# Attention by pairs of heads in native fp32, and a rearranged routing chain, in a two-block fp32 network on one core

## What was changed

**Heads by pairs.** q, k and v stay fp32, without parts. Two heads (k = 0, 1 in the code) share 128 partitions: q and k of the one are in partitions 0 to 63, of the other in 64 to 127. A row's scores are two native fp32 matmuls for each 512 keys, the one on rows 0 to 63 of the array, the other on rows 64 to 127, each into its own PSUM banks. Values are two native fp32 matmuls a block, on columns 0 to 63 and 64 to 127 of the array, into the two halves of one bank; they follow one block behind the transposes (before: two). A block is now turned for both heads: DVE copies the first head's tile out of PSUM, ACT the second's. The two-part low/add steps go, and the gate is a DVE product out of PSUM. The sums are spread into a PSUM bank of the values' pair.

**Order.** Six pairs of 12 blocks. In the second half's eight blocks (512 columns five times, then 384, 256, 128) stand the next pair's rows 0 to 3 (ahead of blocks 0 to 3) and 4 to 6 (ahead of blocks 5 to 7); row 7 stands ahead of the first block of the next pair (first half: 512, 384, 256, 128). The first pair has its rows 0 to 3 ahead of everything and 4 to 7 with its first four blocks; the last pair has no rows beside its second half. DVE does a row's maximum of the first head, then the block's copy, then the maximum of the second head; ACT copies, then does both Exps. Scores of row 0 and of rows 4 to 7 wait until both maxima of the row before are done; of the other rows until the one before that.

**Routing.** score(NT-2) stands ahead of turn(NT-1); three memsets go from DVE to POOL; the counts are fp32r matmuls, those that DVE needs first in front; the shift of a token to its extra block is added for each expert and token (256 columns) ahead of the selection, not after it.

```diff
-    def load_qk(self, engine, h, half, q_dram, k_dram):
-        b, hp, at = h % 2, h // 2, slice(HD * (h % 2), HD * (h % 2) + HD)
...
+    def load_qk(self, engine, hp, q_dram, k_dram):
+        b = hp % 2
+        engine.dma_start(self.qk[b][:, 0, :], q_dram[hp]).then_inc(self.qk_in[b], 16)
+        engine.dma_start(self.qk[b][:, 1, :], k_dram[hp]).then_inc(self.qk_in[b], 16)
...
-                    nc.scalar.activation(qk_hi[:, g % 2, :, :], pt[:, g % 2, :].rearrange("p (j n) -> p j n", j=4),
-                                         ACT.Copy).then_inc(rot_hi, 1)
+                    nc.scalar.activation(qk_sb[:, g % 2, :, :], pt[:, g % 2, :].rearrange("p (j n) -> p j n", j=4),
+                                         ACT.Copy).then_inc(rot_kept, 1)
...
+        for a in range(HALF):
+            yield "rows", a
+        for hp in range(PAIRS):
             for j in range(HALF):
+                if hp == 0:
+                    yield "rows", HALF + j
+                elif j == 0:
+                    yield "rows", NT * hp + NT - 1
+                yield "block", PER * hp + j
+            yield "sums", 2 * hp
             for j in range(NT):
+                if hp + 1 < PAIRS and j != HALF:
+                    yield "rows", NT * (hp + 1) + (j if j < HALF else j - 1)
+                yield "block", PER * hp + HALF + j
+                if j == HALF - 1:
+                    yield "sums", 2 * hp + 1
...
-                    if kind == "block":
-                        if ends(n - 5) is not None and ends(n - 5) // 2 % 2 == 1:
-                            gate(ends(n - 5))
-                        h, r = divmod(n, 12)
-                        if r in (9, 11) and 1 <= h <= 8:
-                            m = 2 * (h - 1) + (r == 11)
-                            next_weights.prepare(pool, m, m + 1)
+                    if kind == "block" and n % 4 == 1 and n < 64:
+                        next_weights.prepare(pool, n // 4, n // 4 + 1)
...
                 def scores(i):
+                    if i >= 1:
+                        pe.wait_ge(maxed, 2 * i if a == 0 or a >= HALF else 2 * (i - 1))
+                    for u in range(0, (a + 1) * P, BANK):
+                        for k in range(2):
+                            at, end = slice(HD * k, HD * k + HD), min(u + BANK, (a + 1) * P)
+                            ins = pe.matmul(bank_of(i, k)[:, u:end], qk[hp % 2][at, 0, a * P:(a + 1) * P],
+                                            qk[hp % 2][at, 1, u:end], start=True, stop=True)
                     ins.then_inc(scored, 1)
...
+                def turn(n, k):
+                    hp, half, j = block_at(n)
+                    if j == 0 and k == 0:
+                        pe.wait_ge(expd, 2 * rows_before(n))
+                    if n >= 1:
+                        pe.wait_ge(kept[k], n)
...
+                    for k in range(2):
+                        pe.wait_ge(kept[k], n + 1)
+                        ins = pe.matmul(ps_o[HD * k:HD * (k + 1), half, at:], vs[:, hp % 2, j, HD * k:HD * (k + 1)],
+                                        pT[:, n % RING, k, at:], start=(j == 0), stop=(j == HALF * half + HALF - 1))
+                    ins.then_inc(summed, 1)
...
+                    else:
+                        turn(n, 0)
+                        turn(n, 1)
+                        if n >= 1:
+                            values(n - 1)
...
+                    nc.vector.tensor_copy(pT[:, n % RING, 0, at:], ps_t[:, 0, at:]).then_inc(kept[0], 1)
+
+                def gate(d):
+                    dve.wait_ge(scaled, d + 1)
+                    dve.wait_ge(summed, PER * (d // 2) + (NT + HALF if d % 2 else HALF))
+                    nc.vector.tensor_tensor(columns(d), ps_o[:, d % 2, :], columns(d), ALU.mult).then_inc(gated, 1)
...
+                    nc.scalar.activation(pT[:, n % RING, 1, at:], ps_t[:, 1, at:], ACT.Copy).then_inc(kept[1], 1)
...
+                if router:
+                    score(NT - 2)
                 turn(NT - 1)
                 if ahead:
                     run_ahead(pe, next_weights, Halves(cols, hT_lo), banks, steps[at:])
                 if router:
-                    score(NT - 2)
                     score(NT - 1)
...
+            nc.gpsimd.memset(fresh[:, :, 1:NT], 1.0).then_inc(filled, 1)
+            nc.gpsimd.memset(fresh[:, :, 0:1], 0.0).then_inc(filled, 1)
+            nc.gpsimd.memset(d2[:, 0, :, 1, :].bitcast(F32), 0.0).then_inc(filled, 1)
             nc.gpsimd.memset(xg[:, :, :], 0.0).then_inc(cleared, 1)
...
-            pe.matmul(pk[:, 0, :, :], c.const("before"), oh[:, :, :], start=True, stop=True)
-            pe.matmul(pn[:, 0, :, :], c.const("ones"), oh[:, :, :], start=True, stop=True).then_inc(ranked, 1)
+            pe.matmul(pn[:, 0, :, :], every[:, :], oh[:, :, :], start=True, stop=True).then_inc(ranked, 1)
+            pe.matmul(pk[:, 0, :, :], earlier[:, :], oh[:, :, :], start=True, stop=True).then_inc(ranked, 1)
...
+            step(V.scalar_tensor_tensor(over[:, :, :], seen[:, :, :], float(P),
+                                        move[:, :].unsqueeze(2).to_broadcast([P, NE, NT]), ALU.is_ge, ALU.mult))
+            step(V.tensor_tensor(seen[:, :, :], seen[:, :, :], over[:, :, :], ALU.add))
...
-            step(V.tensor_reduce(over[:, :, :], wide[:, :, :, :], AX, ALU.add))
-            step(V.scalar_tensor_tensor(over[:, :, :], rank[:, :, :], float(P), over[:, :, :], ALU.is_ge, ALU.mult))
-            step(V.scalar_tensor_tensor(rank[:, :, :], idx12[:, :, :], float(P), rank[:, :, :], ALU.mult, ALU.add))
-            step(V.tensor_tensor(dest_f[:, :, :], rank[:, :, :], over[:, :, :], ALU.add))
+            step(V.scalar_tensor_tensor(dest_f[:, :, :], idx12[:, :, :], float(P), rank[:, :, :], ALU.mult, ALU.add))
```

More of the change, by code:

```diff
@@ L753, in items @@
-        for n in range(BLOCKS, BLOCKS + 6):
-            yield "block", n
-    turns = [(kind, n) for kind, n in items() if kind == "sums" or (kind == "block" and n < BLOCKS)]
-    turn_at = {item: m for m, item in enumerate(turns)}
-    def turns_of_blocks(n):
-        return turn_at["block", n - 1] + 1 if n else 0
+                if hp == 0:
[3 more added lines that the diff above has]
+                yield "block", PER * hp + j
@@ L963, in _ @@
-                    late = n if kind == "block" and n < BLOCKS else None
-                    if kind == "block" and n % 24 in (16, 22):
-                        invert(n // 24 * 2 + (n % 24 == 22))
-                    if kind == "block" and ends(n - 4) is not None:
-                        add(ends(n - 4))
+                    if kind == "rows":
+                        if late is not None:
+                            maxes(late, 1)
+                        maxes(n, 0)
+                        late = n
@@ new lines, in _ @@
+                    if kind == "block":
+                        hp, half, j = block_at(n)
+                        if late is not None and late < rows_before(n):
+                            maxes(late, 1)
+                            late = None
+                        keep(n)
+                        if late is not None:
+                            maxes(late, 1)
+                            late = None
+                        if j == 0:
+                            invert(2 * hp + half)
+                        if j == 2 and n > 2:
+                            gate(2 * hp + half - 1)
@@ L969, in _ @@
+                gate(2 * PAIRS - 1)
             @block.scalar
@@ L1001, in _ @@
                 late = None
                 for kind, n in items():
-                    if late is not None:
+                    if late is not None and (kind == "rows" or kind == "block" and late < rows_before(n)):
                         exps(late)
-                    late = n if kind == "row" else None
+                        late = None
+                    if kind == "rows":
+                        late = n
                     if kind == "sums":
                         keep_scales(n)
-                    if kind == "block" and n < BLOCKS:
-                        keep_hi(n)
@@ L1010, in _ @@
-                    if kind == "block" and ends(n - 3) is not None:
-                        keep_low(ends(n - 3))
+                    if kind == "block":
+                        keep(n)
+                        if late is not None:
+                            exps(late)
+                            late = None
 def out_weights(c, stack, tag, w):
```

355 lines of the change are left out of this document (117 added, 238 removed).

## The computation

```python
q = rope(q.reshape(B, S, N_ATTN_HEADS, HEAD_DIM), pos)
k = rope(k.reshape(B, S, N_ATTN_HEADS, HEAD_DIM), pos)
for window, dilation in ((128, 1), (512, 4), (2048, 16)):
    o_i, lse_i = dilated_window_attn(q, k, v, window, dilation)
mix_w = jax.nn.softmax(jnp.stack(lses, axis=0), axis=0)
o = jnp.sum(mix_w[..., None] * jnp.stack(outs, axis=0), axis=0)
attn_out = o.reshape(B, S, ATTN_WIDTH) * jax.nn.silu(g_attn)
```

```python
g_idx = jnp.argmax(g_logits, axis=-1)
top_v, top_i = lax.top_k(e_in_group, MOE_TOPK)
padded = (counts + MOE_BLOCK - 1) // MOE_BLOCK * MOE_BLOCK
dest_sorted = pstarts[e_sorted] + jnp.arange(A) - starts[e_sorted]
```

## The kernel as it stood

| | us |
|---|---|
| median of 3 runs | 2678.65 |
| lowest and highest | 2678.36, 2679.41 |
| the profiled execution | 2681.12 |
| its span in the trace | 2679.3 |
| PE busy (share of the span) | 2510.7 (94%) |
| DVE, ACT, POOL busy | 1329.3, 1184.7, 611.8 |
| granted TensorE clock, mean | 0.977 |

### Its profile

The page is one execution under the profiler, slowest core; times in us unless marked ns, Lnnn a source line. Parts: engine busy times, 40 slices in busy tenths (PEclk is TensorE's granted clock), DMA queues, the critical chain, the costliest instruction groups (busy, mean ns, idle before and its releaser), DMA issues. The chain is left out here.

```text
span 2679.3 us, 30512 instructions
## 1 busy us (share of the span) xinstructions
PE 2510.7 (94%) x11960; PEld 2055.7 (77%) x11960; DVE 1329.3 (50%) x1712; ACT 1184.7 (44%) x1708; POOL 611.8 (23%) x504
## 2 busy tenths in 40 slices
PE   7999998889999999999998999999977999999993
PEld 6888876667787888878887877885766888888882
DVE  6530317773304121126442943005138888888886
ACT  4212227773332122214232732234225777877773
POOL 0312302323212122332220751254100111111100
PEclk9999999999999999999999999999988999999996
DMA  5433135623311121132324732351546999999986
GB/s 184 152 119 118 52 82 135 157 72 112 116 48 50 45 106 67 59 115 77 113 70 174 267 126 89 128 178 39 171 163 236 380 371 376 395 375 375 380 359 234
DMA packets 169911, 459.97 MB, mean 172 GB/s; under 512 B 18056, under 2 KB 85864, under 8 KB 157096
## 3 DMA queue, kind: packets, MB, share of 16 engines
q1 hardware_dynamic: 105808, 389.96, 40.1%
q10 hardware_dynamic: 51176, 40.94, 4.7%
q0 software_dynamic: 12784, 27.11, 2.9%
HBM read 393.43 MB, written 82.35 MB: 178 GB/s over the span
## 5 line engine op out<-in xcount | busy, mean ns | idle before, releaser
L2880 DVE TENSOR_TENSOR ex_w_lo<-ex_w,ex_w_hi 128x2048 fp32r<-128x2048 f32 x198 | 448.0, 2290 | 73.1 <-ACT ex_w_hi L2819 71.2
L2819 ACT ACTIVATE ex_w_hi<-ex_w 128x2048 fp32r<-128x2048 f32 x198 | 379.0, 1915 | 20.6 <-PE ex_pb L2750 13.7
L220 POOL TENSOR_TENSOR p_w_lo<-w_raw,p_w_hi 128x512 fp32r<-128x512 f32 (+1 forms) x146 | 192.2, 1347 | 626.4 <-ACT p_w_hi L248 593.3
L220 POOL TENSOR_TENSOR p_w_lo_rest<-w_raw,p_w_hi_rest 128x512 fp32r<-128x512 f32 x88 | 118.0, 1373 | 256.3 <-ACT p_w_hi_rest L248 256.3
L273 PE MATMUL p_ps<-p_w_hi,hT_hi 128*128 128x512 f32 (+1 forms) x320 | 121.2, 379 | 0.0
L275 PE MATMUL p_ps<-p_w_hi,hT_lo 128*128 128x512 f32 (+1 forms) x320 | 118.8, 371 | 0.0
L274 PE MATMUL p_ps<-p_w_lo,hT_hi 128*128 128x512 f32 (+1 forms) x320 | 118.6, 371 | 0.0
L248 ACT ACTIVATE p_w_hi<-w_raw 128x512 fp32r<-128x512 f32 (+1 forms) x133 | 74.2, 599 | 98.3 <-PE mix_ps_rest L275 49.6
L2519 POOL DMA_INDIRECT ex_x<-xn_rows,slot_token x33 | 33.5, 1016 | 349.2 <-PE ex_px L2724 323.7
L273 PE MATMUL ex_py<-ex_w_hi,ex_hT_hi 128*128 128x512 f32 x264 | 107.3, 406 | 1.9 <-DVE ex_hT_lo L2889 1.9
L273 PE MATMUL o_ps<-o_w_hi,o_m_hi 128*128 128x512 f32 x256 | 102.4, 400 | 7.0 <-DVE split_cols L1252 7.0
(11 more groups left out here) (513 smaller groups left out, 6564.0 us busy)
## 6 DMA issues: line engine op xcount, KB each, us to landing
ex_w<-w SPq DMA_DIRECT2D x99, 2048.0 KB, 13.9
w_raw<-w_in SPq DMA_DIRECT2D x42, 1024.0 KB, 5.3
w_raw<-w_out SPq DMA_DIRECT2D x8, 1024.0 KB, 7.9
x_rows<-o_x SPq DMA_DIRECT2D x16, 512.0 KB, 2.6
qk_columns<-ml_qk_first ACTq DMA_DIRECT2D x16, 512.0 KB, 3.2
w_raw<-w_xkv SPq DMA_DIRECT2D x8, 1024.0 KB, 6.3
att_first<-k_columns SPq DMA_DIRECT2D x24, 256.0 KB, 7.2
att_v<-v_rows SPq DMA_DIRECT2D x12, 512.0 KB, 4.1
```

The costliest lines, as they stand in the source:

```text
L220: emit(self.lo(n)[:, 0:w], self.half(n // (KC // 2), w)[:, n % (KC // 2), :], self.hi(n)[:, 0:w].bitcast(F32), ALU.subtract).then_inc(self ...
L2819: nc.scalar.activation(w_hi[:, n % RING, :], raw_half(n), ACT.Copy).then_inc(hi_done, 1)
L2880: nc.vector.tensor_tensor(w_lo[:, n % RING, :], raw_half(n), w_hi[:, n % RING, :].bitcast(F32), ALU.subtract).then_inc(down_lo if m == "w2 ...
```

## Expected

PE bounds the projection and experts; attention is a ring of engines waiting for each other, and routing fills none. Span 2679.3 - 19.1 (attention) - 4.9 (routing) = 2655.3, so 2655 us reported; own range 2643 to 2668, chance 0.62.

## Timing with the edit

New time over old: 0.9922, so faster.

The median of four timed runs of the changed kernel is 2658.42 us (2656.27 to 2660.69), against 2679.03 for the kernel before: a ratio of 0.9922, 95% interval 0.9905 to 0.9940, 20.6 us less where 24.0 were forecast. The time lies within the forecast's own range, 3.4 us from its 2655. Its steps did less well than its sum, and the errors went both ways.

A forecast was written before the change was run, and what follows sets the result against it.

The forecast's parts named there:

- both heads stream at once: Attention's scores and values: two heads' matmuls take the time of one, 0.86 us for 512 columns, not 1.72.
- the second rival: Attention: overlap only between neighbours in order, so a lone pair of calls costs three records; 2686 us, chance 0.08.
- the clock's part: Attention: a rival had PE's pauses in long rows lower the clock, doubling PE's own stretches; 2750 us, chance 0.04.
- The hand schedule: Attention followed through the new order: first pair 46.4 us, four middle pairs 33.3 each, last 24.2.
- The price of a switch: Attention on PE: each change between full array, 64 rows and 64 columns costs 0.09 us; bounds nothing to 0.16.
- PE's own stretch: Attention, rows 0 to 3 of the next pair with five blocks, where PE is last: 12.4 us with 15 switches.
- hand sum of 203.8: Attention's six pairs added up: 46.4 + 4 x 33.3 + 24.2 us, before any allowance.
- The 3.0 us of allowance: Attention: 0.5 us a pair added for what a hand schedule leaves out, giving 206.8 us against 225.9.
- DVE's copy: Attention: DVE's copy out of PSUM replaces its subtraction; 0.60 us taken for 512 columns, upper bound 0.69.
- The score's move: Before routing: score(NT-2) ahead of turn(NT-1) ends the router's scores 2.1 us earlier.
- POOL does them in time that it waits: Routing: three memsets leave DVE, saving 0.87 us, and cost nothing on POOL.
- The projection: Stage before attention: dropping low parts and their stores costed at nothing, as PE's stream covers them; 0 to 1.4 us gain.

## Looking back

### Why the prediction came out as it did

**That both heads stream at once: right**, for the 64-row form too, which no row of before showed; nor does a lone pair of calls cost a third record, as the second rival had it, with 1.13 us for four. That was the step on which the sign hung: with it taken away the kernel is slower than before by 2.3%, the clock's part included.

**The hand schedule: right in its mechanism.** The first pair, up to scores(7) of the second, takes 46.8 us (46.4 forecast), the first half with its sums 8.72 + 0.98 = 9.7 (9.5), rows 4 to 6 11.5 (11.4). The two runs that changed DVE's and ACT's order show by their effect that these stretches are the loops that the schedule followed. A pair was 34.6 us instead of 33.3. In the first pair the nearness is luck: the second half's first turn (408.76) comes 22.4 us after attention's start where 23.2 stood (23.0 and 0.2 for the scores ahead of it), and from there it takes 24.4 where the other 23.2 stood. Two sums of the prediction are not right by its own terms. A middle pair's first half is 9.5 in its list, not the 9.9 that it takes off for the first pair, which would have been 46.8 so; and the bounds of its own range add up to 2642 and 2672, not 2643 and 2668.

**The price of a switch: mis-sized**, and it is most of the 1.3 us that a pair took more than forecast: 0.7 in PE's own stretch and 0.2 in the first half. PE's own stretch took 13.36 us instead of 12.4. The streams in it are the forecast's 0.21 + 0.43 + 0.64 + 0.86 + 4.4 + 3.65 + 0.88 = 11.07, and 14 switches (the forecast counted 15) at 0.148 are 2.07; 0.22 is left. The 0.09 came from one place, 494.08 in the earlier trace rows, and only from start to start; the bound, a whole tail of 0.16, was the better value. The prediction cited the rule of the Trainium skill, TensorEngine Tiling (Array Packing) (Tiling Modes, Key Properties), that a change of mode drains the engine, and set it aside for that one row; the 0.148 of these runs agrees with the drain. With 0.148 at 19 switches in six pairs the hand sum of 203.8 becomes 203.8 + 19 x 0.058 x 6 = 210.4, against the 210.5 of the profile without a fall of the clock. By pairs it fits less well: 1.1 us each, where 0.4 came in the first, 1.3 in each of the middle four and 1.2 in the last. The 3.0 us of allowance were less than half of the 6.7 that they had to cover.

**DVE's copy: at its bound.** 512 columns took 0.69 us, like the subtraction, not 0.60:

```profile
452.05 0.69 DVE L857 COPY att_pT<-att_ps_t 128x512 f32<-128x512 f32 x1
```

It cost nothing that shows. From scores(7) to the turn behind ACT's second copy there are 474.49 - 467.78 = 6.71 us, where 6.8 were forecast. The 0.2 of the first half comes behind that turn, 2.99 us instead of 2.7: three switches, and sums of 0.98 instead of 0.88.

**Routing: one saving lost where it was costed at nothing.** The score's move gave 2.05 us (2.1 forecast), the memsets 0.87, the counts 2.85 - 1.84 = 1.0 (from the addition of the choices, 2005.13 before and 1981.53 after, to the scan), the shorter end of the chain 4.37 - 3.42 = 0.95 (from the sum of ranks and counts, rt_seen, to the conversion of the destinations, 2010.50 to 2014.87 before and 1985.88 to 1989.30 after). "POOL does them in time that it waits" left out that the memsets push POOL's long one 1.1 us back, beside a DVE instruction that then waits for it: 1.0 lost, shown by the run that moved it.

**The projection: not nothing.** Attention starts 1.1 to 2.7 us earlier in all eight profiles with the new projection. Two pauses of PE ahead of transposes that wait for DVE, 0.15 and 0.48 us at 44.94 and 59.29 of the kernel before, are gone. From the norm's third transposes (24.22 before, 23.64 after) to attention's first matmul there are 364.3 us in both profiles with the old projection and 362.8 to 363.0 in the eight with the new one: 1.4 to 1.6 less. The bound of 1.4 was about right, the value of nothing wrong. The rest lies ahead of those transposes, which start at 22.95 to 24.64 us in the eight: the projection's matmuls of 512 columns go from 0.63 to 0.39 us there, at a moment that differs from run to run.

**Behind attention** 3.2 us went that no step named. The stages from the output projection's first matmul to the last turn but one take 1366.2 us in both profiles with the old attention and 1362.4 to 1365.5 in the eight with the new one, so at least 0.7 comes with it. PE is idle longer just ahead of that stage with the old attention, 4.6 us in both profiles against 2.6 in the eight; before, then after:

```profile
616.32 0.77 PE L273 MATMUL o_ps<-o_w_hi,o_m_hi 128*128 128x512 f32 x1 [4.61 <-DVE split_cols L1252]
```

```profile
598.67 0.47 PE L273 MATMUL o_ps<-o_w_hi,o_m_hi 128*128 128x512 f32 x1 [2.61 <-DVE split_cols L1163]
```

In the 4 us from that matmul on the clock is 0.50 in both profiles with the old attention and 0.57 to 1.00 in the others, in the 4 us behind them 0.86 and 0.87 against 0.92 to 1.00. That the longer idle brings the lower clock is argued; no run changes the idle alone.

So 3.7 us too much in attention and 0.9 in the routing's chain stood against 5.4 ahead of and behind attention and 0.7 in the last turn, none of them counted in the sum. Of these, 0.6 ahead of attention, up to 2.5 behind it and the 0.7 come and go between executions, with 1.5 of attention's own; the profiled execution was the fastest of its four. The timed median shows 20.6. That the sum ended 3.4 us from the measured time is in part luck: savings that it put too high and savings that it left out stood against each other.

### What to carry to other kernels

Two 64-row or 64-column matmuls of different heads side by side are worth it when the second head's records really start with the first's; read that off the first four records before reading any total. Count the changes of the array's form in the stretch where PE is last, and give each the whole tail. When work is moved to an idle engine, look at what of that engine's own work it pushes back, and which instruction elsewhere then runs beside it.

### What the runs showed of the hardware that was not expected

- A change between full array, 64 rows and 64 columns costs 0.148 us, on average over six of them; parting two stretches of one form makes two.
- Scores of both heads on the same 64 rows, one after the other with PE busy 10.79 of 12 us, brought the granted clock down to 0.50 in every pair (0.82 over a pair); with the heads on different rows it stayed at 1.00 in pairs 2 to 6 of the changed kernel, though PE idled more there.
- A DVE TENSOR_SCALAR of 32 elements took 1.20 us beside POOL's MEMSET of 1.80 and 0.17 without; a TENSOR_TENSOR beside it kept its 0.19.
